# Hybrid encoder block on Trainium2: fewer chunks cast among the conv's gates at set-up, and the order of what surrounds them

## The chip, the cores and the metric

The kernel runs on one Trainium2 chip on all 8 cores; each core works on two of the 16 sequences, with no traffic between cores. Time is device time in microseconds (us) of the slowest core. Engines are named as in the profile: PE (TensorE matmul), PEld (its weight loads), DVE (VectorE), ACT (ScalarE), POOL (GpSimd), SP (SyncE, which only issues DMAs). ACTq, SPq are their instruction queues; L12 is line 12 of the kernel.

## The reference

```python
h = layer_norm(x, ln0_g, ln0_b)
z = h @ w_in[i]
cv, cg, q, k, v, g, ga, gb = jnp.split(z, SPLIT_IDX, axis=-1)
u = cv * jax.nn.sigmoid(cg)
u = causal_depthwise_conv(u, conv_dw_w[i], conv_dw_b[i])
u = jax.nn.silu(layer_norm(u, conv_ln_g[i], conv_ln_b[i]))
y_conv = u @ w_conv_o[i] + b_conv_o[i]
q = rotary(q.reshape(bsz, seq, RET_HEADS, RET_DK), positions)
k = rotary(k.reshape(bsz, seq, RET_HEADS, RET_DK), positions) * (RET_DK ** -0.5)
r = chunk_retention(q, k, v, log_gamma)
r = head_group_norm(r, ret_gn_g[i]).reshape(bsz, seq, RET_V)
y_ret = (jax.nn.silu(g) * r) @ w_ret_o[i]
mix = jax.nn.sigmoid(ga + b_gate[i, 0]) * y_conv + jax.nn.sigmoid(gb + b_gate[i, 1]) * y_ret
h = layer_norm(DEEPNORM_ALPHA * h + mix @ w_out[i], ln1_g[i], ln1_b[i])
a = causal_depthwise_conv(h @ w_ffn_up[i], ffn_dw_w[i], ffn_dw_b[i])
a_gate, a_val = jnp.split(a, 2, axis=-1)
f = (jax.nn.silu(a_gate) * a_val) @ w_ffn_down[i]
e = (p[i] @ w_ple[i]) * jax.nn.sigmoid(h @ w_ple_gate[i] + b_ple_gate[i])
h = layer_norm(DEEPNORM_ALPHA * h + f + e, ln2_g[i], ln2_b[i])
```

Width 1024, sequence 2048, four retention heads, conv width 31, one layer. Inputs and weights are float32.

## The kernel before

Each core has 4096 tokens in 8 blocks of 512 (`b`). The weights, 95 chunks of 128 x 2048, arrive as float32 (1 MB each). In block 0 (and the start of block 1) each chunk is loaded once into a staging region (`stage_load(k)`, issued by SyncE), cast to bfloat16 into a slot of the ring `WR` of 6 (`cast(0, i)`, most of them on ScalarE, some on VectorE), used by TensorE, and written back as bfloat16 (512 KB) to device memory by a DMA on ScalarE's queue; later blocks load the bfloat16 copies. Chunks are staged in the order in which TensorE uses them: 0 to 7 are the conv's gates and values in turn ("cg", "cv", a pair of matmul groups of 8 each), 8 to 13 the first head's q, k, v, v, g, g, then six for each further head. The list `STAGE` names the region of each chunk: "s" and "s2" are halves of the retention state SF, "y0", "y1" of Y32, "r0", "r1", "ra", "rb" parts of RET, "u" is UM, "t0", "t1" are T, "f0", "f1" are FR. A load waits until the last chunk in its region was cast (`stage_user`), and for whatever else lives in the region.

Every engine's order is written out by hand, and each engine executes it in order; a wait holds all that is behind it. SyncE's loop over `wq` issues the loads, at first 0 to 6 at once. Set-up of block 0, by engine:

- VectorE: statistics of x, then the normed input XB in four tiles (`x0_cast`), zeros into the halo of U, eight conv values (`conv_val`: U = (tanh + 1) * value), the rotary angles (`rope_arg`), later the conv's norm.
- GpSimd: reciprocal deviations (`rstd`); four products that spread the conv's weights into CWB (in FR); h itself in four tiles of T (two operations each and a store to `h_kept`, L1617); then 32 DMAs (L1697) that copy the conv's input U, shifted by four taps, into UR: 16 for channels 0 to 511 (into RET), 16 for the rest (into XFS).
- ScalarE: casts 0 to 2, the turned input into BB (`xt_out`), casts 3 to 5, then gates (`conv_gate`, tanh) with two casts after every second gate, i.e. casts 6 to 13; sines; after the conv's matmuls bias and square of each of 8 groups (`conv_out`; the first square waits for all stores of h, as it is written into T), mean, SiLU; then the four heads with further casts (14 on).
- TensorE: turns XB, the eight conv pairs (`conv_in`), the depthwise conv from UR and CWB in two halves of 128 matmuls, each half once its 16 shift copies are there (`ur0_here`), its statistics, the heads.

PSUM banks are a ring of 8. FC has four places, so gate f from 4 on waits for conv value f - 4.

Of the kernel before, what the change touches and what calls it, by code (L numbers as in the profile page):

```python
# [10 lines left out]
ALU = mybir.AluOpType  # L11
# [194 lines left out]
def build_nc(nblk=NBLK):  # L206
# [17 lines left out]
    with contextlib.ExitStack() as st:  # L224
# [6 lines left out]
        def sem(name):  # L231
# [10 lines left out]
        BV = sb("BV", [128, D], F32)  # L242
# [49 lines left out]
            "f0": FR[:, 0:4, :].rearrange("p a t -> p (a t)"), "f1": FR[:, 4:8, :].rearrange("p a t -> p (a t)"),  # L292
            "y0": Y32[:, 0:4, :].rearrange("p a t -> p (a t)"), "y1": Y32[:, 4:8, :].rearrange("p a t -> p (a t)"),
            "u": UM[:, 0:4096].bitcast(F32), "x": XFS[:, 0:4096].bitcast(F32)}
        STAGE = ("s y0 y1 r0 r1 ra rb s y0 y1 r0 r1 s y0 s2 u r0 r1 s t0 t1 r1 y0 y1 f0 f1 s r1 y0 y1 f0 f1 "
                 "y0 y1 f0 f1 u f0 f1 u f0 f1 u f0 f1 u ra rb u ra rb ra rb ra rb ra "
                 "rb ra y0 y1 y0 y1 y0 y1 y0 y1 y0 y1 y0 y1 y0 y1 y0 y1 y0 y1 y0 y1 "
                 "y0 y1 u ra rb x u ra rb x u ra rb x u ra rb").split()
# [512 lines left out]
        def _(act):  # L811
# [147 lines left out]
            cast(0, 5)  # L959
            for f in range(8):  # L960
                conv_gate(0, f)
                if f % 2 == 1:
                    cast(0, 5 + f)
                    cast(0, 6 + f)
            rope(0)
            act.wait_ge(c_par, 16)
            act.wait_ge(*cast_done(13))
            for f in range(8):
                conv_out(0, f)
            conv_mean(0)  # L970
            conv_silu(0)
            for b in range(nblk):
# [570 lines left out]
        def _(pool):  # L1543
# [134 lines left out]
                rstd(0, 0, tt)  # L1678
            pool.wait_ge(c_par, 16)
            pool.wait_ge(id4_made, 1)  # L1680
            for q in range(4):
                n = slice(64 * q, 64 * q + 64)
                tt2(CWB[:, n, :], ID4[:].unsqueeze(1).broadcast_to([128, 64, 32]),
                    pc("cdw", 64 * q, 64).unsqueeze(2).broadcast_to([128, 64, 32]), ALU.mult).then_inc(cw_made, 1)
            for tt in range(4):
                pool.wait_ge(xb_made, tt + 1)
                step(pool.tensor_scalar(out=T[:, tt, :], in0=T[:, tt, :], scalar1=lnc(0, tt, 14), scalar2=1.0, op0=ALU.mult, op1=ALU.mult))
                settle()
                tt2(T[:, tt, :], T[:, tt, :], BV[:], ALU.add).then_inc(h_made, 1)
                h_store(0, tt)  # L1690
            pool.wait_ge(halo_u, 1)
            pool.wait_ge(*cast_done(6))
            for k in range(32):
                if k % 16 == 0:
                    pool.wait_ge(*P.freed(("cv", 0, 3 + 4 * (k // 16))))
                half, g, tap = k // 16, k // 4 % 4, k % 4
                pool.dma_start(out=UR[half][32 * tap:32 * tap + 32, :, g, :],  # L1697
                               in_=U[32 * g:32 * g + 32, 4 * half:4 * half + 4, tap:tap + 540]).then_inc(ur0_here[half], 16)
            for b in range(nblk):
                nxt = b + 1 < nblk  # L1700
                for h in range(H + 1):
# [79 lines left out]
        def _(sp):  # L1781
# [13 lines left out]
            def stage_load(k):  # L1795
                again, i = JOBS[k]
                p = stage_user(k)
                if p is not None:
                    sp.wait_ge(*cast_done(p))
                if k == 15:  # L1800
                    sp.wait_ge(u_kept, 1)
                    for half in range(2):
                        sp.wait_ge(ur0_here[half], 256)
                if k in (24, 25):
                    sp.wait_ge(cw_kept, 16)
                    sp.wait_ge(*P.full(("dw", 0, 7)))
                if k in (19, 20):
                    sp.wait_ge(*P.full(("e", 0)))
                if k == NW:
                    sp.wait_ge(*P.full(("e", 1)))  # L1810
                    sp.wait_ge(c_silu, 16)
                if k in (22, 23):
                    sp.wait_ge(c_silu, 8)
                if k == 36:
                    sp.wait_ge(*P.full(("dw", 0, 7)))
                if k in (46, 47) or (again and 44 <= i < 56):
                    sp.wait_ge(*P.freed(("rt", again, 3, 1)))
                if k in (58, 59):
                    sp.wait_ge(mix_made, 8)
                if again and 79 <= i < 80:  # L1820
                    sp.wait_ge(*P.freed(("wo", 1, 3, 1)))
                if k == 80 or (again and i > 80):
                    for half in range(2):
                        sp.wait_ge(ur_here[half], 256 * (again + 1))
                if k in (81, 82, 83) or (again and i > 80):
                    sp.wait_ge(*P.full(("dw", again + 1, 7)))
                sp.dma_start(out=stage_of(k), in_=wf_d[i]).then_inc(st_here[STAGE[k]], 16)

# [32 lines left out]
                sp.dma_start(out=T[:, tt, :], in_=x_d[tt * 128:(tt + 1) * 128, :]).then_inc(x0_here[tt], 16)  # L1861
            for tt in range(4):
                sp.wait_ge(x0_here[tt], 16)
            for i in range(7):
                stage_load(i)
            pos_load(0)
            sp.dma_start(out=MK[:].rearrange("p h i -> p (h i)"), in_=mk_d).then_inc(c_mk, 16)
            loaded = 7
            seen = set()
            first_read = set()  # L1870
            for n, (b, name) in enumerate(wq):
# [3 lines left out]
            for n, (b, name) in enumerate(wq):  # L1875
# [20 lines left out]
                if wturn[n] is None:  # L1896
                    i = staged.index(n)
                    if i >= loaded:
                        stage_load(i)
                        loaded = i + 1  # L1900
                    if i == 9:
                        for q in range(4):
                            sp.wait_ge(cw_made, q + 1)
                        sp.dma_start(out=cw_d.rearrange("n p c -> p n c"), in_=FRB.rearrange("p (n c) -> p n c", n=4)).then_inc(cw_kept, 16)
# [62 lines left out]
```

## Time and profile before

| | us |
|---|---|
| median of 3 runs | 3208.82 |
| lowest, highest | 3205.46, 3356.29 |
| the profiled execution | 3198.86 |
| its span, slowest core (1) | 3197.3 |
| fastest core (4) | 3168.8 |
| PE busy in the span | 2975.8 (93%) |
| DVE, ACT, POOL busy | 1932.3, 1359.9, 1271.9 |
| DMA | 669.29 MB, mean 209 GB/s |

The span is first to last instruction of the slowest core. Busy times are sums over instructions; the idle time of an engine in brackets behind a row is what it waited before that instruction, with what released it. A DMA's duration in a timeline is that of its issue, not of the transfer; the DMA share is the mean busy share of the core's 16 DMA engines. Queue q1 carries SyncE's DMAs, q10 ScalarE's, q0 GpSimd's.

### The profile page before, as it was taken

The page shows a single profiled execution, that of the slowest core. Times are in us where ns is not written, and L with a number is a line of the kernel's source. Part 1 is how long each engine was busy: PE and PEld are TensorE (multiplying, and loading weights), DVE is VectorE, ACT ScalarE, POOL GpSimd, SP SyncE. Part 2 cuts the span into 40 slices and gives each one's busy share as a digit, 9 for nine tenths or more (in the row PEclk, how much of TensorE's full clock was granted, in tenths as well). Part 3 has the DMA queues.
Part 4 walks back from the last instruction along what each step waited for, and adds up shares of the span by engine and source line. Part 5 has one row for each costly group of instructions (what it writes and reads, how often), then busy time and mean ns, then how long its engine had stood idle before and what let it go on. Part 6 is the DMA issues. An engine that isn't in the chain of part 4 may idle for free.

```text
span 3197.3 us, 51800 instructions; the slowest of 8 cores (3168.8 to 3197.3 us)
## 1 busy us (share of the span) xinstructions
PE 2975.8 (93%) x15774; PEld 1368.6 (43%) x15774; DVE 1932.3 (60%) x3113; ACT 1359.9 (43%) x2053; POOL 1271.9 (40%) x1354
## 2 busy tenths in 40 slices
PE   4598787999999999999999999999999999999897
PEld 2244333344444444444444444444444444444343
DVE  3454565663776557664677547765586647764485
ACT  3476256543463425443353325534253433533151
POOL 6134124164344533365242624355333643433231
PEclk9799898999999999999999999999999999999998
DMA  9799899846765869476665768667684766556543
GB/s 301 242 305 300 299 314 305 289 175 208 186 164 183 216 211 218 157 217 209 191 188 174 215 191 200 182 188 191 209 222 152 211 219 189 158 183 172 178 146 115
DMA packets 272669, 669.29 MB, mean 209 GB/s; under 512 B 99984, under 2 KB 132752, under 8 KB 260240
## 3 DMA queue, kind: packets, MB, share of 16 engines
q1 hardware_dynamic: 232368, 535.16, 57.1%
q0 software_dynamic: 26352, 81.01, 8.0%
q10 hardware_dynamic: 13680, 49.81, 4.0%
q8 instruction: 135, 2.21, 0.3%
q14 instruction: 134, 1.10, 0.1%
HBM read 528.29 MB, written 85.46 MB: 192 GB/s over the span
## 4 chain that ended last, share of the span: by engine, by line
PE 67%; DMA 10%; POOL 6%; DVE 5%; issue 5%; ACT 5%; another core or an unknown queue 1%; ACTq 0%; SPq 0%; DVEq 0%; POOLq 0%
PE PS L473 33%; PE PS L571 9%; PE PS L786 8%; PE PS L699 5%; DMA Y<-weights 4%; POOL T L1554 4%; PE PS L714 3%; PE PS L749 3%; ACT WR L819 2%; DMA WR<-weights_bf 2%; DMA RET<-weights 1%; DMA FR<-weights 1%; PE PS L624 1%; PE PS L605 1%; DVE FR L1125 1%
## 5 line engine op out<-in xcount | busy, mean ns | idle before, releaser
L473 PE MATMUL PS<-BA,WR 128*128 128x512 bf16 x3328 | 742.7, 383 | 31.9 <-DVE FR L1125 22.8
L473 PE MATMUL PS<-BB,WR 128*128 128x512 bf16 x3072 | 696.0, 382 | 21.4 <-ACT XFS L855 8.3
L1125 DVE SCALAR_TENSOR_TENSOR FR<-PS,PAR,FR 128x511 f32<-128x511 f32 x704 | 508.4, 747 | 72.4 <-ACT ZHT L1076 34.6
L473 PEld LDWEIGHTS PS<-BA,WR 128*128 128x128 bf16 x3328 | 327.0, 99 | 437.1 <-issue 55.8
L473 PEld LDWEIGHTS PS<-BB,WR 128*128 128x128 bf16 x3072 | 299.5, 98 | 379.2 <-issue 33.5
L571 PE MATMUL PS<-WR,BB 128*128 128x512 bf16 x2048 | 450.8, 380 | 5.7 <-ACT RET L916 2.9
L1554 POOL TENSOR_TENSOR RET<-FR 128x512 bf16<-128x512 f32 x176 | 225.3, 1280 | 489.1 <-ACT FR L1063 489.1
L1073 ACT ACTIVATE FR<-PS,PAR 128x512 f32<-128x512 f32 x352 | 272.9, 779 | 242.6 <-PE PS L473 213.7
L1554 POOL TENSOR_TENSOR RET<-XFS 128x512 bf16<-128x512 f32 x128 | 160.0, 1270 | 431.1 <-DVE XFS L1122 429.7
L571 PEld LDWEIGHTS PS<-WR,BB 128*128 128x128 bf16 x2048 | 200.0, 98 | 250.3 <-issue 14.6
L786 PE MATMUL PS<-WR,RET 128*128 128x512 bf16 x1320 | 291.2, 382 | 17.0 <-DVE ST L1122 7.0
L1554 POOL TENSOR_TENSOR T<-T,BV 128x1024 f32<-128x1024 f32 x92 | 223.1, 2425 | 49.4 <-DVE XFS L1122 40.7
L699 PE MATMUL PS<-RET,WR 128*128 128x512 bf16 x1024 | 225.4, 382 | 15.8 <-DVE WR L1122 13.8
L1560 POOL TENSOR_SCALAR SMALL<-SMALL 128x1 f32<-128x1 f32 x96 | 36.7, 383 | 508.0 <-DVE SMALL L1131 471.3
L1122 DVE TENSOR_TENSOR XFS<-PS,CS 128x512 f32<-128x512 f32 x256 | 163.1, 686 | 72.7 <-PE PS L473 64.0
L786 PEld LDWEIGHTS PS<-WR,RET 128*128 128x128 bf16 x1320 | 129.0, 98 | 179.0 <-issue 29.0
L922 ACT ACTIVATE RET<-PS,PAR 128x512 bf16<-128x512 f32 x128 | 87.6, 686 | 192.9 <-PE PS L571 189.5
L833 ACT ACTIVATE T<-T,SMALL 128x1024 f32<-128x1024 f32 x88 | 107.2, 1234 | 145.2 <-POOL SMALL L1564 143.7
L1122 DVE TENSOR_TENSOR RET<-RET 128x512 bf16<-128x512 f32 x128 | 107.7, 866 | 91.1 <-ACT RET L916 90.1
L699 PEld LDWEIGHTS PS<-RET,WR 128*128 128x128 bf16 x1024 | 100.3, 99 | 137.7 <-issue 20.9
L1125 DVE SCALAR_TENSOR_TENSOR T<-PS,T 128x512 f32<-128x512 f32 x128 | 83.5, 687 | 116.4 <-PE PS L786 62.1
L916 ACT ACTIVATE RET<-PS,SMALL 128x512 f32<-128x512 f32 x128 | 96.1, 775 | 113.8 <-POOL SMALL L1580 112.6
(157 smaller groups left out, 3652.7 us busy)
## 6 DMA issues: line engine op xcount, KB each, us to landing
WR<-weights_bf SPq DMA_DIRECT2D x651, 512.0 KB, 4.8
weights_bf<-WR ACTq DMA_DIRECT2D x95, 512.0 KB, 10.0
Y<-weights SPq DMA_DIRECT2D x33, 1024.0 KB, 9.8
RET<-weights SPq DMA_DIRECT2D x29, 1024.0 KB, 11.4
h_kept<-T POOLq DMA_DIRECT2D x32, 512.0 KB, 4.8
T<-h_kept SPq DMA_DIRECT2D x32, 512.0 KB, 7.4
GV<-rowvecs POOLq DMA_DIRECT2D x31, 512.0 KB, 8.1
RET<-UM SPq DMA_DIRECT2D x112, 135.0 KB, 7.1
```

Of the source, the lines that this page charges most:

```text
L473: ins = pe.matmul(out, lhsT=W[:, kt, cols], rhs=X[:, kt, :], start=kt == 0, stop=kt == 7)
L571: ins = pe.matmul(bk[:], lhsT=BB[:, kt, tt * 128:(tt + 1) * 128], rhs=W[kt // 4][:, kt % 4, :], start=kt == 0, stop=kt == 7)
L699: ins = pe.matmul(bk[:], lhsT=W[:, kt, :], rhs=RTT[:, kt, :], start=kt == 0, stop=kt == 15)
L714: ins = pe.matmul(bk[:], lhsT=MIX[:, kt, tt * 128:(tt + 1) * 128], rhs=W[half, kt // 4][:, kt % 4, :], start=kt == 0, stop=kt == 7)
L749: ins = pe.matmul(bk[:], lhsT=BA[:, kt, tok], rhs=W[kt // 4][:, kt % 4, :], start=kt == 0, stop=kt == 7)
L786: ins = pe.matmul(bks[tt][:], lhsT=HID[:, j, tt * 128:(tt + 1) * 128], rhs=W[:, k, :], start=j == 0, stop=j == NJ - 1)
L833: act.activation(out=T[:, tt, :], in_=T[:, tt, :], func=AF.Identity, bias=lnc(kind, tt, 15), scale=lnc(kind, tt, 14)).then_inc(l_norm[kind ...
L916: act.activation(out=RN[:, tt % 2, :], in_=bank(key)[:], func=AF.Identity, bias=yc(n, 40 + tt), scale=yc(n, 32 + tt)).then_inc(P.free_sem( ...
L1073: ins = act.activation(out=A2[:, j % 4, part, :], in_=bank(key)[:], func=AF.Identity, bias=pc("fdb", c), scale=pc("fdw", c * 3 + 2))
L1122: return dve.tensor_tensor(out=out, in0=in0, in1=in1, op=op)
L1125: return dve.scalar_tensor_tensor(out=out, in0=in0, scalar=scalar, in1=in1, op0=op0, op1=op1)
L1554: return pool.tensor_tensor(out=out, in0=in0, in1=in1, op=op)
```

## The change

It changes the order of the set-up of block 0; the work and the bytes stay the same.

- ScalarE casts 6 and 7 after gate 1 and nothing after the other gates; casts 8 to 11 follow the last gate, 12 the conv's output 3, and 13 output 7.
- GpSimd makes the conv's weights only when all four tiles XB are made. It makes h in halves: two tiles, the first half's 16 shift copies, two tiles, the second half's.
- SyncE issues loads 0 to 7 at once (load 7 goes to "s2" in place of "s"), and load 8 and all later ones only when the last conv value is there. Regions of 7 to 17 shift; UM is now that of load 17. The store of the conv's weights (2 MB) is issued behind load 12 in place of load 9.

```diff
--- before.py
+++ after.py
@@ -292,7 +292,7 @@
             "f0": FR[:, 0:4, :].rearrange("p a t -> p (a t)"), "f1": FR[:, 4:8, :].rearrange("p a t -> p (a t)"),
             "y0": Y32[:, 0:4, :].rearrange("p a t -> p (a t)"), "y1": Y32[:, 4:8, :].rearrange("p a t -> p (a t)"),
             "u": UM[:, 0:4096].bitcast(F32), "x": XFS[:, 0:4096].bitcast(F32)}
-        STAGE = ("s y0 y1 r0 r1 ra rb s y0 y1 r0 r1 s y0 s2 u r0 r1 s t0 t1 r1 y0 y1 f0 f1 s r1 y0 y1 f0 f1 "
+        STAGE = ("s y0 y1 r0 r1 ra rb s2 s y0 y1 r0 r1 s s2 r0 r1 u s t0 t1 r1 y0 y1 f0 f1 s r1 y0 y1 f0 f1 "
                  "y0 y1 f0 f1 u f0 f1 u f0 f1 u f0 f1 u ra rb u ra rb ra rb ra rb ra "
                  "rb ra y0 y1 y0 y1 y0 y1 y0 y1 y0 y1 y0 y1 y0 y1 y0 y1 y0 y1 y0 y1 "
                  "y0 y1 u ra rb x u ra rb x u ra rb x u ra rb").split()
@@ -959,14 +959,18 @@
             cast(0, 5)
             for f in range(8):
                 conv_gate(0, f)
-                if f % 2 == 1:
-                    cast(0, 5 + f)
-                    cast(0, 6 + f)
+                if f == 1:
+                    cast(0, 6)
+                    cast(0, 7)
+            for i in range(8, 12):
+                cast(0, i)
             rope(0)
             act.wait_ge(c_par, 16)
-            act.wait_ge(*cast_done(13))
+            act.wait_ge(*cast_done(10))
             for f in range(8):
                 conv_out(0, f)
+                if f % 4 == 3:
+                    cast(0, 12 + f // 4)
             conv_mean(0)
             conv_silu(0)
             for b in range(nblk):
@@ -1678,24 +1682,25 @@
                 rstd(0, 0, tt)
             pool.wait_ge(c_par, 16)
             pool.wait_ge(id4_made, 1)
+            pool.wait_ge(xb_made, 4)
             for q in range(4):
                 n = slice(64 * q, 64 * q + 64)
                 tt2(CWB[:, n, :], ID4[:].unsqueeze(1).broadcast_to([128, 64, 32]),
                     pc("cdw", 64 * q, 64).unsqueeze(2).broadcast_to([128, 64, 32]), ALU.mult).then_inc(cw_made, 1)
-            for tt in range(4):
-                pool.wait_ge(xb_made, tt + 1)
-                step(pool.tensor_scalar(out=T[:, tt, :], in0=T[:, tt, :], scalar1=lnc(0, tt, 14), scalar2=1.0, op0=ALU.mult, op1=ALU.mult))
-                settle()
-                tt2(T[:, tt, :], T[:, tt, :], BV[:], ALU.add).then_inc(h_made, 1)
-                h_store(0, tt)
             pool.wait_ge(halo_u, 1)
-            pool.wait_ge(*cast_done(6))
-            for k in range(32):
-                if k % 16 == 0:
-                    pool.wait_ge(*P.freed(("cv", 0, 3 + 4 * (k // 16))))
-                half, g, tap = k // 16, k // 4 % 4, k % 4
-                pool.dma_start(out=UR[half][32 * tap:32 * tap + 32, :, g, :],
-                               in_=U[32 * g:32 * g + 32, 4 * half:4 * half + 4, tap:tap + 540]).then_inc(ur0_here[half], 16)
+            for half in range(2):
+                for tt in range(2 * half, 2 * half + 2):
+                    step(pool.tensor_scalar(out=T[:, tt, :], in0=T[:, tt, :], scalar1=lnc(0, tt, 14), scalar2=1.0, op0=ALU.mult, op1=ALU.mult))
+                    settle()
+                    tt2(T[:, tt, :], T[:, tt, :], BV[:], ALU.add).then_inc(h_made, 1)
+                    h_store(0, tt)
+                if half == 0:
+                    pool.wait_ge(*cast_done(6))
+                pool.wait_ge(*P.freed(("cv", 0, 3 + 4 * half)))
+                for k in range(16):
+                    g, tap = k // 4, k % 4
+                    pool.dma_start(out=UR[half][32 * tap:32 * tap + 32, :, g, :],
+                                   in_=U[32 * g:32 * g + 32, 4 * half:4 * half + 4, tap:tap + 540]).then_inc(ur0_here[half], 16)
             for b in range(nblk):
                 nxt = b + 1 < nblk
                 for h in range(H + 1):
@@ -1797,7 +1802,9 @@
                 p = stage_user(k)
                 if p is not None:
                     sp.wait_ge(*cast_done(p))
-                if k == 15:
+                if k == 8:
+                    sp.wait_ge(*P.freed(("cv", 0, 7)))
+                if k == 17:
                     sp.wait_ge(u_kept, 1)
                     for half in range(2):
                         sp.wait_ge(ur0_here[half], 256)
@@ -1861,11 +1868,11 @@
                 sp.dma_start(out=T[:, tt, :], in_=x_d[tt * 128:(tt + 1) * 128, :]).then_inc(x0_here[tt], 16)
             for tt in range(4):
                 sp.wait_ge(x0_here[tt], 16)
-            for i in range(7):
+            for i in range(8):
                 stage_load(i)
             pos_load(0)
             sp.dma_start(out=MK[:].rearrange("p h i -> p (h i)"), in_=mk_d).then_inc(c_mk, 16)
-            loaded = 7
+            loaded = 8
             seen = set()
             first_read = set()
             for n, (b, name) in enumerate(wq):
@@ -1898,7 +1905,7 @@
                     if i >= loaded:
                         stage_load(i)
                         loaded = i + 1
-                    if i == 9:
+                    if i == 12:
                         for q in range(4):
                             sp.wait_ge(cw_made, q + 1)
                         sp.dma_start(out=cw_d.rearrange("n p c -> p n c"), in_=FRB.rearrange("p (n c) -> p n c", n=4)).then_inc(cw_kept, 16)
```

## Rows read from the trace of the kernel before

**Rows 1.** Windows: busy us of PE, PEld, DVE, ACT, POOL; PEclk, DMA share, GB/s

```profile
0.00:118.00 118.00, 45.12 (x288) 20.59 (x288) 38.61 (x56) 37.28 (x30) 60.26 (x68) 0.86 0.96 300
118.00:165.00 47.00, 37.55 (x266) 17.32 (x267) 23.17 (x39) 30.51 (x39) 4.99 (x4) 0.88 0.53 180
165.00:640.00 475.00, 392.11 (x2003) 177.31 (x2001) 265.86 (x398) 263.96 (x320) 142.46 (x156) 0.92 0.93 304
640.00:3197.00 2557.00, 2501.02 (x13220) 1153.40 (x13218) 1604.62 (x2621) 1028.15 (x1666) 1064.19 (x1127) 0.99 0.64 188
```

**Rows 2.** Timeline of ScalarE, 47 to 165 us: start us, duration us, instruction

```profile
47.75 1.91 ACT L819 ACTIVATE WR<-RET 128x2048 bf16<-128x2048 f32 x1 [1.35 <-DMA RET<-weights]
...
64.18 1.91 ACT L819 ACTIVATE WR<-SF 128x2048 bf16<-128x2048 f32 x1 [14.53 <-DMA SF<-weights]
...
132.19 0.68 ACT L866 ACTIVATE T<-PS,PAR 128x512 bf16<-128x512 f32 x1
...
159.95 1.93 ACT L819 ACTIVATE WR<-RET 128x2048 bf16<-128x2048 f32 x1
...
162.88 1.90 ACT L819 ACTIVATE WR<-RET 128x2048 bf16<-128x2048 f32 x1
```

**Rows 3.** Timeline of GpSimd, 23 to 115 us, its DMA issues too

```profile
23.86 16.38 POOL L1554 TENSOR_TENSOR FR<-ID,PAR 128x2048 bf16<-128x2048 bf16 x4
...
44.42 0.65 POOL L1617 DMA_DIRECT2D h_kept<-T  x1 [0.56 <-POOL T L1554]
...
49.31 0.60 POOL L1617 DMA_DIRECT2D h_kept<-T  x1 [0.55 <-POOL T L1554]
...
69.33 8.72 POOL L1697 DMA_DIRECT2D RET<-UM  x16 [9.46 <-DVE UM L1125]
...
105.49 9.18 POOL L1697 DMA_DIRECT2D XFS<-UM  x16 [27.44 <-DVE UM L1125]
```

**Rows 4.** Timeline of SyncE, which only issues DMAs, 23 to 165 us

```profile
23.59 0.33 SPq L1827 DMA_DIRECT2D SF<-weights  x1
...
40.32 0.39 SPq L1904 DMA_DIRECT2D convw_bf<-FR  x1
...
70.78 0.98 SPq L1827 DMA_DIRECT2D SF<-weights  x1
...
122.83 0.33 SPq L1827 DMA_DIRECT2D UM<-weights  x1
...
164.85 0.33 SPq L1827 DMA_DIRECT2D RET<-weights  x1
```

**Rows 5.** Timeline of VectorE: two groups of the norm, conv values 6 and 7

```profile
20.09 1.28 DVE L1125 SCALAR_TENSOR_TENSOR XFS<-T,SMALL,BV 128x1024 bf16<-128x1024 f32 x1
...
24.41 8.74 DVE L1125 SCALAR_TENSOR_TENSOR XFS<-T,SMALL,BV 128x1024 bf16<-128x1024 f32 x2 [0.64 <-POOL SMALL L1564]
...
103.59 1.29 DVE L1125 SCALAR_TENSOR_TENSOR UM<-XFS,PS 128x512 bf16<-128x512 f32 x2 [26.12 <-ACT XFS L855]
```

**Rows 6.** Timeline of TensorE: six conv pairs, the conv's two halves

```profile
35.96 23.13 PE L473 MATMUL PS<-BB,WR 128*128 128x512 bf16 x96 [1.66 <-ACT BB L839]
...
101.52 8.98 PE L537 MATMUL PS<-RET,FR 128*32 128x512 bf16 x128 [25.18 <-DMA RET<-UM]
...
123.01 8.48 PE L537 MATMUL PS<-XFS,FR 128*32 128x512 bf16 x128 [12.51 <-DMA XFS<-UM]
```

**Rows 7.** GpSimd's DMA queue in 50:76, 76:101.5, 105.5:123: packets, MB, engines' share

```profile
q0 software_dynamic: 676, 2.41, 24.3%
q0 software_dynamic: 668, 1.90, 29.0%
q0 software_dynamic: 768, 2.21, 55.4%
```

**Rows 8.** The four stores of h (L1617): time to landing

```profile
DMA to landing us min/median/max: 16.2/16.5/17.1
```

**Rows 9.** Chain of waits: the DMA wait after 198 us, start us, us

```profile
198.26 29.29 DMA FR<-weights
```

## The prediction

> **What bounds the kernel now.** I read the windows first, because the change touches only the set-up and the question is what the set-up waits for. [rows 1] cut the span in four. From 640 us to the end TensorE is busy 2501 of 2557 us: nothing in the diff runs there, so what is gained or lost before 640 us should arrive at the end one for one. From 165 to 640 us the DMA engines are 93% busy at 304 GB/s while TensorE idles 83 us: the float32 weights stream in and their bfloat16 copies out, and the stream sets the pace. From 0 to 118 us the DMA share is 0.96, but from 118 to 165 us it is 0.53: 22 us of DMA time lie unused in 47 us. This hole is the only large thing that a reordering can give back, since the change moves no byte away; it is also the bound on what it can give.
>
> Then the timelines, to see who makes the hole. SyncE issues loads in order; after load 14 at 70.78 us it stands until 122.83 us at the load into UM (index 15) [rows 4], which waits for the last shift copies of the conv's halo. TensorE starts the conv's second half at 123.01 us, having waited for the same copies [rows 6]; they were issued by GpSimd from 105.49 us on [rows 3], since VectorE made the last conv values at 103.59 us [rows 5]. Those values were late because ScalarE casts two chunks after each pair of gates: gates 2 and 3 stood behind cast 7 (64.18 us, after 14.5 us of waiting for its load) [rows 2], and so on down the list. So what the change must move is the landing of the second shift copies, 122.8 us; every later step (conv's end at 132.9 us, heads, casts 16 and 17) hangs on it with nothing else late.
>
> **Part 1: conv weights behind the first norm.** VectorE's last two normed tiles took 8.74 us beside GpSimd's four products, against 1.28 us for one that ran without them [rows 5]. Now they take 2 x 1.28 = 2.6 us and end at 27.0 instead of 33.15. This is worth nothing on the path: ScalarE copies the turned tiles only after cast 2, which waits for its load, so TensorE still starts at 35.96 us [rows 6]. GpSimd's products (16.38 us [rows 3]) run 27.0 to 43.4, 3.2 us later than now; TensorE needs them only after 70 us.
>
> **Part 2: only the conv's chunks cast among the gates.** Load 7 goes to a region nobody used, and is issued with the first seven instead of after cast 0 (23.59 us [rows 4]), thus ahead of positions and mask. It landed at 64.18 us, cast 6's at 47.75 us [rows 2]; at some 5 us a megabyte it now lands at about 53, cast 7 ends at 55 and gates 2 and 3 at 57. TensorE then is the limit: six pairs took 23.13 us, 3.86 a pair, to 59.1 us [rows 6]; two more end at 66.8. The last conv value comes at 67 us, 38 us earlier than now (104.9).
>
> **Part 3: loads 8 and later behind the conv's values.** SyncE's queue runs dry at about 58 us and is filled again at 67. In these 9 us the first shift copies fill most of the engines; I take 3 us of DMA time as lost. That is hidden, as there is a spare of 22 us in [rows 1]; it would cost 3 us if the hole after 118 us vanished. Casts 8 to 11 stand on ScalarE ahead of the rotary sines and the conv's outputs, and their loads land one each 5 us to about 87, so ScalarE comes to the conv's outputs at 91, before the second half has its data. The conv weight store of 2 MB, now issued at 40.32 us [rows 4], goes behind load 12; nobody waits for it until load 24.
>
> **Part 4: h in halves, and the second shift copies.** This is the step that decides. Two stores of h were issued 4.9 us apart at 44.42 and 49.31 [rows 3], so a tile of h costs GpSimd 4.9 us. New order: products to 43.4, two tiles to 53, wait for conv value 3 at 59, sixteen shift copies of 0.55 us each (8.72 us in all [rows 3]) to 68, two tiles to 78, sixteen shift copies to 87. Conv_out's wait for the last h store is no bound: issued at 77, landing some 16.5 us later [rows 8], at 94.
>
> The landing of the second copies is not shown by any row, so I bound it. From below: when SyncE's queue was empty the second copies landed 17.3 us after their first issue (105.49 to 122.8 [rows 3, 4]); that gives 78 + 17 = 95. But the queue will not be empty: from 67 us on, loads 8 to 16 and the 2 MB store lie in it (11.5 MB). The copies of the first half met exactly this: 69.33 to TensorE's start at 101.52 [rows 3, 6], 32.2 us, which gives 110. From above by work: in 25.5 us beside SyncE's queue GpSimd's had 29.0% and moved 1.90 MB [rows 7], 3.9 us of engine time a MB, so a half (16 x 135 KB, 2.21 MB) is 8.6 us; the stores of h took 0.243 x 26 = 6.3 us for 2.41 MB [rows 7], so two tiles are 2.7 us. The first half's copies, issued from 59 us against an almost empty queue until 67, should be through at about 79; behind them 2.7 + 8.6 = 11.3 us at 29% take 39 us: 118. I take 116, nearer to the upper estimate because two h stores and a rest of the first half lie ahead of these copies, where before less than one MB did. At a share of 0.25 it would be 124, at the 0.20 of an extra queue always full 135.
>
> The page "DMA: Bandwidth & Descriptors" of the Trainium skill (section "Queues, rings and completion order") says that each engine serves the queues that hold work in turn, a packet at a time. For three full queues that would be a third each and a landing at 113 us, a sum 3 us better than from the row; the row's 29.0% [rows 7] is a little under it, and the row is used.
>
> **Part 5: what follows the conv.** Conv second half 8.48 us and the last output 1.4 us as now [rows 2, 6]: its end moves from 132.9 to 126.1, by 6.8 us. Cast 13 now stands between the last output and the mean, which has to wait for TensorE's sums anyway: 2.3 us of casting beside 2.3 us of waiting, 0.5 us lost. The load of index 21 waited for cast 17 (issued 164.85 [rows 4], when that cast ended at 164.8 [rows 2]); in the new order its region was used by index 16, so it goes after cast 16, 161.9 at present: 2.9 us earlier. From there on the stream is the pace (a chunk landed 29 us after its issue [rows 9]), so it counts whole.
>
> **The sum.** 6.8 - 0.5 + 2.9 = 9.2 us gained. The profiled execution took 3198.86 us: 3190 after. It lies 10 us below the median of the three runs, 3208.8, which gives 3200 for the median after (0.3% less).
>
> **Rivals.** (a) Slower, by one mechanism: the second shift copies land after 122.8 us. They stand behind two h tiles and behind 11.5 MB of SyncE's; from 79 us they have 44 us for 11.3 us of engine time, so it decides at a share of 0.26. For it: the share was 0.243 in the stretch with ScalarE's writes active [rows 7], and casts 8 to 12 write there; against it: that stretch wasn't always backed up, since only one tile came each 4.9 us. At 0.20 they land at 135, 12.5 us late, and cast 13's 0.5, less 2.9: about 10 us slower, median 3219. (b) A larger gain: GpSimd's queue fares as in the uncontended row and the copies land by 100. Then conv ends 22 us earlier, but the DMA engines become the limit: of the 22 us idle in [rows 1], 3 are lost at 58 to 67 and some stay; 18 us, median 3191. (c) The gain isn't kept: the head start makes TensorE overtake the stream, and the 93% stretch gives only what the DMA engines saved. For it: [rows 1, 9]; against it: the hole is shortened by about the gain in any case. Then 0 to 3 us, median 3207. (d) TensorE's clock, 0.86 before 118 us and 0.88 after [rows 1], falls further in the longer wait between the conv's halves (88 to 116 us against 110.5 to 123): the second half took 8.48 us after a wait of 12.5 and the first 8.98 after 25.2 [rows 6], so 0.5 us at most.
>
> **How the numbers follow.** Forecast (gain 3 to 15 us) 0.48; (a) 0.22; (b) 0.18; (c) 0.12; (d) changes nothing by itself. The range goes from a gain of 24, somewhat beyond (b), to a loss of 6, into the middle of (a): 3185 to 3215; it leaves out the worse half of (a) and little of (b). All cases lie within 0.8% of the present time, and 2% is 64 us, about what a measurement of this kernel can tell from no change: more than the whole hole, hence 0.97 for within 2%; 0.01 faster; 0.02 slower.
>
> **What would show it.** Right: TensorE's eight conv pairs in one stretch to about 67 us; last conv value at 67; SyncE's load 8 at 67; the second copies issued at 78 to 87 and the conv's second half starting at 116; the DMA share from 118 to 165 well above 0.53; the load behind cast 16. Wrong: the second half starting after 123 with GpSimd's queue under 0.26 of the engines; or starting before 105; or an equal conv gain that is gone at 640 us. A run of TensorE's pairs broken at gates 2 and 3 would say that load 7 landed late.

## The result, and the profile after

| | before | after |
|---|---|---|
| the profiled execution | 3198.86 | 3196.85 |
| its span, slowest core | 3197.3 | 3195.3 |
| ratio of the times, 95% interval | | 0.9946 [0.9928, 0.9964] |
| the same kernel run again | | 0.9949 [0.9935, 0.9963] |

The change makes the kernel 0.54% faster: 17 us of 3208.8, which is about 3191.5 (the median of all ten runs, 3259.85, contains five in which one die or both ran at a lower clock; such runs are left out of the ratios). The forecast was 3200, a gain of 9 us. The two profiled executions stand only 2 us apart, too little to read a gain from: on its slowest core the changed kernel was granted a clock of 0.88 from 165 to 640 us, against 0.92 [rows 1]. The stage marks below do not suffer from that.

The windows of the changed kernel, same columns as [rows 1], slowest core:
```profile
0.00:118.00 118.00, 52.62 (x416) 24.57 (x416) 41.23 (x63) 43.58 (x42) 58.75 (x68) 0.84 0.97 316
...
118.00:165.00 47.00, 41.59 (x194) 18.74 (x195) 31.49 (x53) 35.45 (x38) 12.14 (x14) 0.96 0.69 248
...
165.00:640.00 475.00, 403.53 (x1977) 176.82 (x1976) 254.23 (x381) 255.70 (x314) 142.41 (x150) 0.88 0.92 295
```
The hole after 118 us is smaller (DMA share 0.69 for 0.53), and TensorE does more work before 118 us (416 matmuls against 288; the conv's second half is now among them). The timelines of TensorE, GpSimd, SyncE and VectorE, in that order, answer to [rows 6], [rows 3], [rows 4] and [rows 5]:
```profile
35.14 29.40 PE L473 MATMUL PS<-BB,WR 128*128 128x512 bf16 x128 [6.79 <-ACT BB L839]
...
74.42 9.53 PE L537 MATMUL PS<-RET,FR 128*32 128x512 bf16 x128 [9.88 <-DMA RET<-UM]
...
108.34 9.63 PE L537 MATMUL PS<-XFS,FR 128*32 128x512 bf16 x128 [24.39 <-DMA XFS<-UM]
```

```profile
27.35 14.41 POOL L1558 TENSOR_TENSOR FR<-ID,PAR 128x2048 bf16<-128x2048 bf16 x4 [3.14 <-DVE XFS L1129]
...
56.65 8.87 POOL L1702 DMA_DIRECT2D RET<-UM  x16 [5.22 <-DVE UM L1129]
...
70.03 0.60 POOL L1621 DMA_DIRECT2D h_kept<-T  x1 [0.58 <-POOL T L1558]
...
75.49 9.42 POOL L1702 DMA_DIRECT2D XFS<-UM  x16
```

```profile
65.48 0.33 SPq L1834 DMA_DIRECT2D SF<-weights  x1
...
90.27 8.43 SPq L1834 DMA_DIRECT2D RET<-weights  x2
...
108.13 0.33 SPq L1834 DMA_DIRECT2D UM<-weights  x1
...
148.43 0.33 SPq L1834 DMA_DIRECT2D RET<-weights  x1
```

```profile
24.72 2.48 DVE L1129 SCALAR_TENSOR_TENSOR XFS<-T,SMALL,BV 128x1024 bf16<-128x1024 f32 x2 [0.64 <-POOL SMALL L1568]
...
64.72 0.69 DVE L1129 SCALAR_TENSOR_TENSOR UM<-XFS,PS 128x512 bf16<-128x512 f32 x1 [1.04 <-PE PS L473]
```

TensorE runs its eight conv pairs in one stretch, 35.14 to 64.5 us; the last conv value is made at 64.72 us, not at 103.59. SyncE issues load 8 at 65.48, so it issued nothing between 22 and 65 us. The first half's 16 copies are issued at 56.65 and the conv's first half starts at 74.42, the second half's at 75.49 and 108.34. Load 21 goes out at 148.43, not at 164.85.

Cores differ by up to 8 us here (the second half starts between 106.4 and 114.4 us in the changed kernel), so the experiments are compared by marks that are the median over the eight cores of one profiled execution: the start of TensorE's second conv half (the second copies have landed), load 21, the first load of the residual (L1859 in the changed kernel), and the last stage load of all.

| kernel | second half | load 21 | residual | last stage load | ratio, interval |
|---|---|---|---|---|---|
| before | 121.0 | 163.5 | 306.6 | 593.2 | 1 |
| changed | 110.5 | 150.5 | 294.4 | 585.6 | 0.9946 [0.9928, 0.9964] |
| changed, again | 111.3 | 151.2 | 294.8 | 584.3 | 0.9949 [0.9935, 0.9963] |
| no hold | 127.1 | 166.3 | 311.1 | 598.3 | 1.0010 [0.9988, 1.0031] |
| h in one piece | 110.7 | 150.5 | 294.1 | 582.2 | 0.9959 [0.9941, 0.9976] |
| part 2 alone | 124.2 | 164.2 | 309.2 | 601.6 | 1.0019 [0.9995, 1.0042] |
| longer hold | 100.8 | 148.2 | 292.0 | 580.8 | 0.9947 [0.9924, 0.9970] |
| both copies first | 105.6 | 156.5 | 299.5 | 587.2 | one time |
| part 2 and hold | 108.8 | 148.4 | 293.5 | 583.2 | 0.9948 [0.9923, 0.9973] |
| part 1 alone | 121.4 | 163.9 | 307.6 | 596.8 | one time |
| longer hold, casts later | 103.7 | 143.3 | 292.1 | 580.9 | 0.9939 [0.9922, 0.9956] |
| casts later | 112.6 | 152.4 | 299.0 | 588.0 | 0.9986 [0.9968, 1.0003] |

In the changed kernel 10.5 us are gained at the second half, 13 at load 21, and 12 are still there at the residual. By 290 us the DMA engines of a core had moved 88.4 MB, 3.4 MB more than the 85.0 before (means over the cores), which is 11 us of the stream at the 304 GB/s of [rows 1]. At the last stage load the lead is 7.6 us, and 8.9 in the repeat; against part 1 alone, whose other marks are those of the kernel before, it is 11.2 and 12.5. So the marks show that most of the head start is kept, and leave open whether a few us of it are lost by 590 us. The time's interval, 12 to 23 us, holds the 12 at the residual and reaches above it.

### The profile page after: what moved, and what is told of

The parts are those of the page before. It is cut to its first block, busy times and chain, and to the rows that moved or that the text cites. A ratio compares the mean times of both kernels' runs of the same rounds, so it can differ in the third digit from the quotient of the medians.

```text
span 3195.3 us, 51798 instructions; the slowest of 8 cores (3160.6 to 3195.3 us)
## 1 busy us (share of the span) xinstructions
PE 2997.0 (94%) x15774; PEld 1372.1 (43%) x15774; DVE 1925.7 (60%) x3113; ACT 1359.1 (43%) x2053; POOL 1271.3 (40%) x1354
## 4 chain that ended last, share of the span: by engine, by line
PE 67%; DMA 11%; POOL 7%; ACT 5%; issue 5%; DVE 4%; ACTq 0%; SPq 0%; DVEq 0%; POOLq 0%
PE PS L473 33%; PE PS L571 10%; PE PS L786 8%; PE PS L699 4%; POOL T L1558 4%; PE PS L714 3%; PE PS L749 3%; DMA Y<-weights 3%; DMA WR<-weights_bf 2%; ACT WR L819 2%; DMA RET<-weights 1%; PE PS L624 1%; DMA SF<-weights 1%; PE PS L605 1%; PE PS L756 1%
## 5 line engine op out<-in xcount | busy, mean ns | idle before, releaser
L1129 DVE SCALAR_TENSOR_TENSOR FR<-PS,PAR,FR 128x511 f32<-128x511 f32 x704 | 508.1, 746 | 71.6 <-ACT ZHT L1080 33.7
L1564 POOL TENSOR_SCALAR SMALL<-SMALL 128x1 f32<-128x1 f32 x96 | 36.7, 383 | 510.1 <-DVE SMALL L1135 473.7
```

What stands on the lines that cost most here:

```text
L1129: return dve.scalar_tensor_tensor(out=out, in0=in0, scalar=scalar, in1=in1, op0=op0, op1=op1)
```

## The experiments

The theory after the result: what GpSimd's DMA queue can move decides, and it moves little while SyncE's queue is full. The first question is therefore whether the copies land earlier because they are issued earlier (ScalarE's order) or because SyncE's queue is empty when the first of them are issued (the hold on load 8).

**The changed kernel again**, unaltered.

> The changed kernel, unaltered, for a narrower interval and as the mark for the others of this job. In its first trace the second shift copies landed at 108.1 us (TensorE's start on the second half), the last conv output ended at 119.3, and load 21 was issued at 148.4. Both theories: the same marks within 2 us, ratio to the kernel before 0.993 to 0.997.

Core 1: first half at 72.87, second at 109.05, load 21 at 149.22; ratio 0.9949. Load 21 differs by 0.8 us from the first trace, and the four medians over the cores differ by 0.5 to 1.3: marks 2 us or more apart mean something.

**No hold.** The stream goes on past the conv's chunks as soon as regions are free.

```diff
-                if k == 8:
-                    sp.wait_ge(*P.freed(("cv", 0, 7)))
                 if k == 17:
```

> The changed kernel without SyncE's wait for the last conv value ahead of load 8, so that the stream goes on as soon as regions are free. Theory A (GpSimd's queue moves 80 to 96 KB a us while SyncE's holds work, whatever the issue times; 79 KB a us in the kernel before, 96 in the changed one): from 56.7 us on it has 6 MB (a rest of h, both halves, two tiles), so the second copies land at 119 to 131 us and the gain falls from 17 us to between 8 and -5: ratio 0.997 to 1.001. Rival B (a half lands 32 us after its first issue, as measured in both kernels): still 108 us, and with the stream further ahead a ratio at or below the changed kernel's, 0.993 to 0.995.

GpSimd's issues and TensorE's halves on core 1, then SyncE's and GpSimd's queues (q1, q0) from 60 to 70 us, and GpSimd's from 60.9 to 94 (packets, MB, engines' share):

```profile
60.91 8.86 POOL L1702 DMA_DIRECT2D RET<-UM  x16 [9.22 <-DVE UM L1129]
...
79.61 9.02 POOL L1702 DMA_DIRECT2D XFS<-UM  x16
...
94.00 8.83 PE L537 MATMUL PS<-RET,FR 128*32 128x512 bf16 x128 [26.24 <-DMA RET<-UM]
...
127.62 7.57 PE L537 MATMUL PS<-XFS,FR 128*32 128x512 bf16 x100 [24.79 <-DMA XFS<-UM]
...
q1 hardware_dynamic: 303, 1.89, 56.6%
...
q0 software_dynamic: 164, 0.50, 14.4%
...
q0 software_dynamic: 843, 2.48, 21.4%
```

and the same in the changed kernel, both queues from 60 to 70 us and GpSimd's from 74.4 to 108.2:

```profile
q0 software_dynamic: 749, 2.17, 93.4%
q1 hardware_dynamic: 19, 0.16, 7.8%
...
q0 software_dynamic: 1053, 3.25, 30.7%
```

Theory A holds and rival B falls. Without the hold the copies are issued only 4 us later than in the changed kernel, but the second half starts at 127.62, and the whole gain is gone (1.0010). In the ten microseconds from 60 to 70 us SyncE's queue moved only 0.16 MB in the changed kernel (its first new load is issued at 65.48 us), and GpSimd's moved 2.17 MB, as much as a half has, at 93.4% of the engines; without the hold SyncE's moved 1.89 MB and GpSimd's 0.50 MB at 14.4%. Over the whole wait it moved 2.48 MB in 33.1 us, 75 KB a us, and in the changed kernel 3.25 MB in 33.8, 96 KB a us.

The page "DMA: Bandwidth & Descriptors" of the Trainium skill (section "Queues, rings and completion order") lets an engine take the queues with work in turn. Shares of 27.4% (part 2 alone, below), 29.0% [rows 7] and 30.7% in long stretches come near a third for three queues; the 24.3% of [rows 7] and the 14.4% and 21.4% here are below it, and the measured shares decide.

**h in one piece.** All four tiles of h ahead of both halves' copies.

```diff
-            for half in range(2):
-                for tt in range(2 * half, 2 * half + 2):
-                    ...
-                    h_store(0, tt)
+            for tt in range(0, 4):
+                ...
+                h_store(0, tt)
+            for half in range(2):
                 if half == 0:
                     pool.wait_ge(*cast_done(6))
```

> The changed kernel with all four tiles of h made ahead of both halves' shift copies on GpSimd. The first copies are issued at 61 us in place of 56.7, the second at about 71 in place of 75.5. Theory A: first half there at about 82, then 2.2 MB at 96 KB a us: second half at 105, 3 us earlier than in the changed kernel; ratio 0.001 lower than its. Rival B: 32 us after issue, 103. Rival C (making h in halves is what brings the gain): 115 or later.

```profile
61.05 8.77 POOL L1702 DMA_DIRECT2D RET<-UM  x16
...
69.81 9.11 POOL L1702 DMA_DIRECT2D XFS<-UM  x16
...
88.66 9.12 PE L537 MATMUL PS<-RET,FR 128*32 128x512 bf16 x128 [24.37 <-DMA RET<-UM]
...
112.43 9.18 PE L537 MATMUL PS<-XFS,FR 128*32 128x512 bf16 x128 [14.65 <-DMA XFS<-UM]
```

A miss on all sides. The second copies are issued 6 us earlier and yet land no earlier: 110.7 against 110.5 and 111.3 us as medians. The first copies, issued at 61 us, stand only 4 us before SyncE's load 8 (65.22 us) and land at 88.66, 14 us later than in the changed kernel on this core and 10 by the median; what the second ones gain in issue, they lose behind the first. So the halves of h are worth nothing here, in either direction, and the ratio, 0.9959, cannot be told from the changed kernel's.

**Part 2 alone**, on the kernel before: ScalarE's order and load 7's region, no hold.

```diff
-        STAGE = ("s y0 y1 r0 r1 ra rb s y0 y1 r0 r1 s y0 s2 u r0 r1 s ...
+        STAGE = ("s y0 y1 r0 r1 ra rb s2 s y0 y1 r0 r1 s s2 r0 r1 u s ...
-                if f % 2 == 1:
-                    cast(0, 5 + f)
-                    cast(0, 6 + f)
+                if f == 1:
+                    cast(0, 6)
+                    cast(0, 7)
+            for i in range(8, 12):
+                cast(0, i)
...
+                if f % 4 == 3:
+                    cast(0, 12 + f // 4)
...
-            for i in range(7):
+            for i in range(8):
```

> The kernel before with part 2 alone: ScalarE's new order of casts and gates, load 7 in its new region and issued with the first ones (and with it the new regions up to 17). No hold on load 8, conv weights and h on GpSimd and the conv weight store as before. The last conv value should come at 66 us. Theory A: from 60 us on GpSimd's queue has 5.7 MB beside a full SyncE queue: second copies at 119 to 131 us, so gain 0 to 5 us, ratio 0.998 to 1.001, although the conv values are 38 us earlier. Rival B: second copies issued at 69 land at 101, ratio 0.992 to 0.994, better than the whole change.

```profile
39.11 30.54 PE L473 MATMUL PS<-BB,WR 128*128 128x512 bf16 x128 [2.54 <-ACT BB L839]
...
97.39 9.71 PE L537 MATMUL PS<-RET,FR 128*32 128x512 bf16 x128 [27.74 <-DMA RET<-UM]
...
124.34 9.89 PE L537 MATMUL PS<-XFS,FR 128*32 128x512 bf16 x128 [17.24 <-DMA XFS<-UM]
...
63.01 8.88 POOL L1701 DMA_DIRECT2D RET<-UM  x16 [0.89 <-DVE UM L1129]
...
71.88 8.96 POOL L1701 DMA_DIRECT2D XFS<-UM  x16
...
q0 software_dynamic: 1804, 5.39, 27.4%
```

Theory A again. The conv pairs run in one stretch and the second copies are issued 33 us earlier than before (71.88 for 105.49), but they land at 124.34: 5.39 MB went through GpSimd's queue from 63 to 124 us (the last line), 88 KB a us. All of the earlier issue is lost in the queue: 1.0019, no gain. Undisturbed pairs of TensorE, by themselves, bring nothing.

**Part 2 and the hold**, on the kernel before; conv weights beside the norm and h in one piece as before.

```diff
+                if k == 8:
+                    sp.wait_ge(*P.freed(("cv", 0, 7)))
                 if k == 17:
...
-                    if i == 9:
+                    if i == 12:
```

(on top of the edit above)

> The kernel before with part 2 (ScalarE's order, load 7's region) and the hold on load 8 with the weight store behind load 12, but with the conv weights on GpSimd beside the norm and h in one piece as before. Theory A: the two together are what the gain comes from, each alone gave nothing: second copies at 111 to 113 us as with h whole, load 21 at 151 to 153, ratio 0.9945 to 0.9965. Rival E (the conv weights behind the norm matter too): copies at 115 or later and a ratio of 0.998 or above.

```profile
81.19 9.10 PE L537 MATMUL PS<-RET,FR 128*32 128x512 bf16 x128 [15.02 <-DMA RET<-UM]
...
108.01 9.34 PE L537 MATMUL PS<-XFS,FR 128*32 128x512 bf16 x128 [17.73 <-DMA XFS<-UM]
...
67.10 0.33 SPq L1833 DMA_DIRECT2D SF<-weights  x1
...
147.84 0.33 SPq L1833 DMA_DIRECT2D RET<-weights  x1
```

The two together give the whole gain: marks at or 2 us ahead of the changed kernel's, ratio 0.9948. Part 2 without the hold gave nothing. The hold without part 2 was not run: as written it can't stand, since cast 8 then stands among the gates and waits for a load that would wait for the last gate's value. The store of the conv's weights moved behind load 12 together with the hold and was not tried apart; the kernel without the hold has it there too and gains nothing.

**Part 1 alone.**

```diff
             pool.wait_ge(id4_made, 1)
+            pool.wait_ge(xb_made, 4)
             for q in range(4):
```

> The kernel before with part 1 alone: the conv weights on GpSimd wait for the fourth normed tile. The norm's last two casts take 2.5 in place of 8.7 us. Theory A: worth nothing, since the turned tiles wait for cast 2 and the copies for the last conv value: TensorE's conv pairs start at 35 to 37 us, second copies land at 121 to 125 us, load 21 at 163 to 167. Rival E: the marks move by 3 us or more.

The first three marks stand within 1 us of the kernel before (121.4, 163.9, 307.6), though the norm's last two casts took 2.48 us. The last mark is 3.6 us later. Worth nothing, as forecast, by the marks; its time is a single one.

**A longer hold.** Load 12 and all later ones only when both halves' copies have landed.

```diff
                 if k == 8:
                     sp.wait_ge(*P.freed(("cv", 0, 7)))
+                if k == 12:
+                    for half in range(2):
+                        sp.wait_ge(ur0_here[half], 256)
```

> The changed kernel with a second hold: SyncE issues load 12 and all later ones only when both halves' shift copies have landed. Theory A (bytes in GpSimd's queue against a full or an empty SyncE queue): loads 8 to 11 (4.2 MB, issued at 65.5 us) are through at about 84, then the copies have the engines: second half at 93 to 96 us in place of 108 to 109, last conv output at 106. Cast 13 then waits for its load, behind load 12 and the 2 MB store, to about 110, so some 9 of the 13 us stay; ratio 0.991 to 0.993. Rival D (the stream is the limit, an idle SyncE queue is paid for later): copies at 95 all the same, but the DMA time lost behind 84 us comes back before 300 us, ratio 0.994 to 0.997, no better than the changed kernel. Rival B (32 us from issue): 108 us.

```profile
70.87 8.46 PE L537 MATMUL PS<-RET,FR 128*32 128x512 bf16 x128 [6.45 <-DMA RET<-UM]
...
96.89 9.10 PE L537 MATMUL PS<-XFS,FR 128*32 128x512 bf16 x128 [17.56 <-DMA XFS<-UM]
...
q0 software_dynamic: 705, 2.01, 59.5%
...
103.31 1.91 ACT L819 ACTIVATE WR<-RET 128x2048 bf16<-128x2048 f32 x1 [7.95 <-DMA RET<-weights]
...
112.39 1.91 ACT L819 ACTIVATE WR<-SF 128x2048 bf16<-128x2048 f32 x1 [1.88 <-DMA SF<-weights]
...
141.31 0.33 SPq L1837 DMA_DIRECT2D RET<-weights  x1
```

The copies land at 96.89 on core 1, just beyond theory A's 93 to 96, by the median of cores 10 us ahead of the changed kernel; from 84 to 97 us GpSimd's queue had 59.5% of the engines and 155 KB a us. But load 21 gains only 2 to 3 us and the time nothing that can be told (0.9947, from two times), which is rival D's range. Two ways to lose it are open: cast 12 waited 7.95 us for its load ahead of conv output 4 and cast 13 another 1.88, or the DMA engines themselves are the limit. The run after next tells them apart.

**Both copies first.** Two tiles of h, both halves' copies, the other two tiles.

```diff
-            for half in range(2):
-                for tt in range(2 * half, 2 * half + 2):
+            for tt in range(0, 2):
                     ...
+            for half in range(2):
                 if half == 0:
                     pool.wait_ge(*cast_done(6))
                 ...
+            for tt in range(2, 4):
+                ...
+                h_store(0, tt)
```

> The changed kernel with GpSimd's order two tiles of h, both halves' copies, then the other two tiles. The second copies are issued at about 65.5 us and nothing lies between the halves. Theory A: 2.2 MB at 96 KB a us from 74 on, second half at 97 us; but the last store of h is issued at 84 and comes behind 4.4 MB: it lands at 100 to 108, and the conv's first square waits for it, so that the conv's outputs end at 112 to 119, against 119 to 120 in the changed kernel; ratio 0.993 to 0.995. Rival B: copies at 97 too. If instead the order of h does not matter, copies stay at 108.

```profile
102.45 9.63 PE L537 MATMUL PS<-XFS,FR 128*32 128x512 bf16 x128 [20.52 <-DMA XFS<-UM]
...
111.34 0.69 ACT L866 ACTIVATE T<-PS,PAR 128x512 bf16<-128x512 f32 x1 [14.23 <-DMA h_kept<-T]
...
122.91 6.17 PE L556 MATMUL PS<-T,ONB 128*128 128x512 bf16 x16 [10.83 <-ACT T L866]
...
66.04 9.17 POOL L1702 DMA_DIRECT2D XFS<-UM  x16 [0.70 <-DVE UM L1129]
...
85.01 0.62 POOL L1621 DMA_DIRECT2D h_kept<-T  x1 [0.57 <-POOL T L1558]
```

Copies at 102.45 (105.6 by the median), not 97; the conv's sums begin at 122.91, later than the changed kernel's 119.66, because the last store of h, issued at 85.01, holds the conv's first square until 111.34. The expected side effect was there and dearer than expected: the conv's outputs end at 122.6 on this core, where 112 to 119 was expected, and load 21 comes at 156.5, 5 to 6 us behind. Its time is a single one and decides nothing.

**Longer hold, casts later.** As the longer hold, and casts 12 and 13 moved into ScalarE's wait for the conv's norm.

```diff
                 conv_out(0, f)
-                if f % 4 == 3:
-                    cast(0, 12 + f // 4)
...
                 act.preload_act_table_set("silu_and_others")
+                if b == 0:
+                    cast(0, 12)
+                    cast(0, 13)
```

> The kernel of the longer hold (loads 12 on only when both halves' copies have landed), with casts 12 and 13 moved from between the conv's outputs into ScalarE's wait for the conv's norm, 6.9 us long. There the second copies landed 10 us earlier than in the changed kernel (median of the cores 100.8 against 111.3 us), but load 21 only 3 us earlier (148.2 against 151.2), as cast 12 waited 8 us for its load ahead of output 4 and cast 13 another 2. Theory A2 (those casts ate the rest): copies at 100 to 101, load 21 at 142 to 144, kept to load's end; ratio 0.991 to 0.994. Rival D (the DMA engines are the limit by now, loads land late whatever the conv does): load 21 at 146 or later, or the gain gone at the residual's first load (292 us there); ratio 0.994 to 0.996.

Its windows on core 1, with those of the changed kernel for the same stretch below (columns as in [rows 1]):

```profile
118.00:150.00 32.00, 28.25 (x134) 12.70 (x132) 22.59 (x36) 26.19 (x27) 7.42 (x6) 0.95 0.97 307
...
150.00:200.00 50.00, 49.65 (x276) 24.31 (x275) 27.27 (x57) 41.73 (x45) 18.93 (x33) 1.00 1.00 324
```

```profile
118.00:150.00 32.00, 27.59 (x131) 12.65 (x132) 19.50 (x29) 22.70 (x26) 4.99 (x4) 0.95 0.56 194
...
150.00:200.00 50.00, 48.64 (x260) 23.15 (x259) 29.70 (x60) 41.77 (x43) 19.51 (x30) 1.00 0.99 337
```

Both theories are right in part. Load 21 comes at 143.3 us, 7 to 8 ahead of the changed kernel and 5 ahead of the longer hold alone, so the casts had eaten the rest of the conv's gain. But at the residual 2.5 us are left (292.1 against 294.4 and 294.8), no more than the longer hold had alone (292.0). The DMA share from 118 to 200 us is 0.97 and 1.00, so the hole is used up, but with loads that the longer hold had kept back: by 118 us the engines had moved 33.9 MB, where the changed kernel's had moved 36.7, and by 290 us both had moved nearly the same, 88.8 and 88.4 MB (means over the cores). The stream is no further ahead, and an earlier TensorE then waits for it. The ratio, 0.9939, is the lowest measured, but its interval overlaps the changed kernel's; I don't call it better.

**Casts later**, without the longer hold.

> The changed kernel with casts 12 and 13 moved in the same way and no longer hold. Theory: cast 12 stood in the wait between the halves and cast 13 cost 0.5 us behind the last output, so this is worth 0.5 us: second copies at 111, load 21 at 150 to 152, ratio 0.993 to 0.996 as the changed kernel's. If it moves load 21 by 2 us or more, cast 13 had a price that the prediction missed.

SyncE's issues on core 2, and below them its load 17 on the same core in the repeat of the changed kernel:

```profile
96.84 36.26 SPq L1835 DMA_DIRECT2D RET<-weights  x2
...
133.30 0.33 SPq L1835 DMA_DIRECT2D UM<-weights  x1
...
152.94 0.33 SPq L1835 DMA_DIRECT2D RET<-weights  x1
```

```profile
106.69 0.33 SPq L1834 DMA_DIRECT2D UM<-weights  x1
```

A miss. Load 21 stayed at 152.4, but the residual's load is 4 us later and the ratio 0.9986, so that more than half of the gain in time is lost (three quarters by the ratio; one of its ten times, 3220.62 us, lies 19 us above the next, and without it the ratio would be 0.998). Cast 12 has a second use that the expectation left out: load 16 goes into its region. Of the two loads in the first row SyncE stood at the second, load 16, up to 133.1 us with loads 17 and 18 behind it. On every core load 17 goes out between 125 and 139 us, where the changed kernel and its repeat have 106 to 116. By 290 us the engines had moved 87.4 MB (mean over the cores), 1 MB less than in the changed kernel, which is 3 us of the stream. A cast placed between the conv's outputs is not only work to hide but what lets the stream go on.

## Why the prediction was right, and where it was off

- **What bounds it**: right in that only DMA work brought forward counts. The changed kernel had moved 3.4 MB more by 290 us. The longer hold brought the conv 7 to 10 us further ahead and filled the hole (0.97 with the casts later), but moved only 0.3 to 0.4 MB more than the changed kernel by 290 us, and 2.5 us were left at the residual.
- **Part 1, worth nothing**: borne out by the marks of its run alone. The norm's two casts took 2.48 us as forecast (2.6), the products 14.41 in place of 16.38.
- **Part 2**: the step is right (pairs to 64.5 for a forecast 66.8, load 7 cast at 51.5, last value at 64.7 for 67). But it was not told that it is worth nothing without the hold; its run alone shows 1.0019.
- **Part 3** is the step that was valued wrongly. It was costed as a loss of 3 us, hidden, and no gain was put against it. The runs show that it carries the change: 16 us between the changed kernel and the one without it at the second half's start (111 against 127), and the whole gain in time. The working of part 4 used the hold without saying so, where it let the first copies run "against an almost empty queue".
- **Part 4**, the landing of the second copies: the term mis-sized. Forecast 116, measured 108.3 on the slowest core and 110.5 and 111.3 as medians over the cores. Two parts of it on the slowest core: the first copies were through at 74.4 and not at 79 (issued 2 us earlier, and there in 17.8 us, where [rows 3, 4] have 17.3), and 3.25 MB behind them took 33.8 us, where 39 us were forecast. By the medians over the cores the first copies were through at 77.2 and 79.6 us, as forecast, and the miss lies in the second part alone (33.7 and 32.4 us). The nearer row was the landing of the first half before, 32.2 us from first issue, which gave 110; the estimate by shares gave 118, and I leaned to it. The range (3185 to 3215) had room for that.
- **h in halves** was thought part of what decides; it is not. One piece gives the same landing.
- **Part 5**: from the end of the last conv output to load 21 it is 29.1 us on the slowest core of the changed kernel and 32.0 before: 2.9 us gained, 2.4 forecast, so the 0.5 us for cast 13 can't be seen. The rival that this is given back (c) fell at the residual, where 12 us are kept; whether a part of them is given back by the last stage load stays open.
- **Rival (d)**, the clock, was priced too low for the slowest core: its second half took 9.63 us at a granted clock of 0.73 after a wait of 24.39, against 8.48 us at 0.83 before, 1.15 us more where 0.5 was the most. Over the cores the mean is 9.38 against 9.13 us.
- **Rival (a)**, the copies landing late, was the right one to fear: it is what both kernels without the hold do (124 and 127 us), with shares of 27.4% and, without the hold, 21.4% in the wait for the first copies. The changed kernel stayed clear of it by the hold. The 0.20 by which the rival was priced was seen over no whole wait.
- **The sum**: 9 us forecast, 17 measured (12 to 23); by the marks 12 to 13. The gain was put at little more than half of its size. 17 us lie outside the forecast's own case (3 to 15) and next to the 18 us of rival (b), whose mechanism did not come: the copies landed at 108 to 111 us, not by 100. That the range held the time owes something to its width. On the slowest core the last conv output ends at 119.4 for 132.9, 13.5 us earlier; with the 2.9 of part 5 that is 16.4, which is what load 21 gained there (164.85 to 148.43).

## What to carry to other kernels

When a stream of large loads and a few small, urgent transfers share the DMA engines, look at what the urgent queue gets while the other is full; here it was 14 to 31% of the engines, and holding the stream back for 40 us (load 8 goes out at 65.48 us, without the hold at 25.62), which would have stood still later on in any case [rows 4], was what made an earlier issue arrive earlier. Price a hold by what it gives to others, not only by what it delays. A cast or a copy that frees a region is a signal to the stream too: before moving it into idle time, see which load waits for it.

## What the runs showed that I had not expected

- Transfers issued 33 us earlier landed 1 to 3 us later (part 2 alone), since the queue's rate and not the issue set the landing: 88 KB a us beside a full SyncE queue, 217 KB a us (changed kernel, 60 to 70 us) while SyncE's moved next to nothing.
- Within a saturated set-up the order of two small batches on one queue made no difference to the landing of the last (110.5 against 110.7 us), even though it was issued 6 us earlier.
- Filling the hole in DMA work after 118 us was not worth its size in time: the longer hold filled it with loads that it had kept back before, and by 290 us the engines had moved 88.8 MB, against 88.4.
- GpSimd's products beside the casts of VectorE had made both slower: four products 14.41 us alone and 16.38 beside them, VectorE's two casts 2.48 and 8.74 us. Both fell and the marks did not move (part 1 alone).
